# A mixture-of-experts layer: x1 dispatched without a normalised copy, 5 MB of expert 1 loaded ahead of the routing, w2 with four rows per partition

**Profiler page.** How to read it: one execution, slowest core, us unless ns; L and a number is a source line. 1 busy time by engine, 2 the same in 40 slices (tenths; PEclk the granted TensorE clock), 3 DMA queues, 4 the chain that set the end, 5 groups by cost and what they waited for, 6 DMA issues and landing times.

```text
span 1384.3 us, 20630 instructions
## 1 busy us (share of the span) xinstructions
PE 1306.0 (94%) x8039; PEld 748.6 (54%) x8039; DVE 503.4 (36%) x1125; ACT 151.6 (11%) x305; POOL 124.6 (9%) x225
## 2 busy tenths in 40 slices
PE   6999999989999999999999989999999999999996
PEld 4777787767776554444444444444444444444442
DVE  2223799995025322222222222322222322222222
ACT  1012343003116000000000000000000000000000
POOL 0000009940000000000000000000000000000000
PEclk9999999999999999999999999999999999999998
DMA  9953142173334999999999999999999999999993
GB/s 347 316 194 111 43 160 84 60 268 122 122 125 187 370 426 426 425 424 425 424 426 427 425 425 425 424 425 426 426 425 424 425 425 425 426 426 416 426 425 121
DMA packets 68222, 458.70 MB, mean 331 GB/s; under 512 B 11835, under 2 KB 14357, under 8 KB 35534
## 3 DMA queue, kind: packets, MB, share of 16 engines
q1 hardware_dynamic: 55765, 440.54, 77.0%
q10 hardware_dynamic: 8105, 13.08, 2.8%
q0 software_dynamic: 4320, 4.65, 1.0%
HBM read 464.03 MB, written 8.18 MB: 341 GB/s over the span
## 4 chain that ended last, share of the span: by engine, by line
PE 52%; DMA 46%; issue 1%; DVE 1%; ACT 0%; SPq 0%; ACTq 0%; DVEq 0%
DMA wbuf<-in_w 45%; PE bank L704 13%; PE bank L1005 13%; PE bank L836 9%; PE bank L973 4%; PE bank L1032 3%; PE bank L677 3%; PE bank L650 3%; DMA x_sb<-in_x_prompt 1%; PE bank L922 1%; PE bank L978 0%; PE bank L944 0%; PE bank L719 0%; PE bank L759 0%; PE bank L893 0%
## 5 line engine op out<-in xcount | busy, mean ns | idle before, releaser
L1005 PE MATMUL bank<-wbuf,reg 128*64 128x256 f32 x3968 | 464.3, 384 | 45.6 <-DMA wbuf<-in_w 43.8
L1005 PEld LDWEIGHTS bank<-wbuf,reg 128*64 128x64 f32 x3968 | 273.8, 137 | 283.2 <-issue 96.3
L1091 DVE TENSOR_TENSOR x_sb<-x_sb,bank 128x512 f32<-128x512 f32 (+1 forms) x260 | 166.7, 684 | 265.6 <-PE bank L973 261.5
L1032 PE MATMUL bank<-wbuf,reg 128*64 128x512 f32 x992 | 223.6, 598 | 0.5 <-ACT reg L622 0.5
L704 PE MATMUL bank<-reg,wbuf 128*128 128x288 f32 x768 | 190.1, 406 | 0.0
L704 PEld LDWEIGHTS bank<-reg,wbuf 128*128 128x128 f32 x768 | 144.4, 190 | 38.2
L1032 PEld LDWEIGHTS bank<-wbuf,reg 128*64 128x64 f32 x992 | 66.4, 136 | 155.8 <-issue 135.6
L973 PE MATMUL bank<-reg 64*128 64x512 f32 x496 | 139.8, 642 | 1.1 <-DVE reg L1447 1.1
L836 PE MATMUL bank<-reg,wbuf 128*128 128x288 f32 x512 | 126.8, 409 | 3.8 <-issue 3.8
L1192 DVE SCALAR_TENSOR_TENSOR reg<-reg,small 128x256 f32<-128x256 f32 x348 | 122.8, 429 | 0.0
L836 PEld LDWEIGHTS bank<-reg,wbuf 128*128 128x128 f32 x512 | 97.9, 192 | 31.1 <-issue 4.1
(11 more groups left out here) (204 smaller groups left out, 537.1 us busy)
## 6 DMA issues: line engine op xcount, KB each, us to landing
wbuf<-in_w SPq DMA_DIRECT2D x186, 2048.0 KB, 24.6
wbuf<-in_w_in SPq DMA_DIRECT2D x28, 1024.0 KB, 11.8
wbuf<-in_w_out SPq DMA_DIRECT2D x16, 1024.0 KB, 10.1
x_sb<-in_x_prompt ACTq DMA_DIRECT2D x4, 1024.0 KB, 6.1
h_rows<-reg ACTq DMA_DIRECT2D x2, 1024.0 KB, 4.7
out<-x_sb SPq DMA_DIRECT2D x4, 512.0 KB, 4.2
reg<-in_cache_k ACTq DMA_DIRECT2D x1, 1024.0 KB, 14.4
x_sb<-in_cache_v ACTq DMA_DIRECT2D x1, 1024.0 KB, 12.0
```

The lines of the kernel that those rows point to most:

```text
L1005: ins = pe.matmul(bank[b][BLK * half_:BLK * half_ + BLK, 0:256], xw[:, 2 * (k % 8) + k // 8, :], w[:, k, 256 * half_:256 * half_ + 256], s ...
L1032: ins = pe.matmul(bank[2 + part_][BLK * half_:BLK * half_ + BLK, :], hT[:, c % 2, c // 2, :], w[:, c, 1024 * half_ + 512 * part_:1024 * ha ...
L1091: return dve.tensor_tensor(out, a, b, ALU.add)
```

**Timings so far.**

- median of 3 runs: 1388.48 us (1385.91 to 1388.5)
- profiled execution, its own time: 1386.47 us
- span of its profile: 1384.3 us
- TensorE matmul busy: 1306.0 us (94%)
- TensorE weight load busy: 748.6 us (54%)
- VectorE busy: 503.4 us (36%)
- ScalarE busy: 151.6 us (11%)
- GpSimd busy: 124.6 us (9%)
- HBM read: 464.03 MB, 341 GB/s over the span
- chain of waits that ended last: TensorE 52%, DMA 46% (expert weights 45%)

**Reference program.**

```python
def hybrid_layer(x, ...):
    n = rms_norm(x, norm1_g)
    ...                                               # conv and attention groups
    x = x + jnp.concatenate([c, o], axis=-1) @ w_out  # "x1" in the kernel
    h2 = rms_norm(x, norm2_g).reshape(B * T, D_MODEL)
    y = x + hier_moe(h2, w_rg, b_rg, w_re, b_re, w1, w3, w2).reshape(B, T, D_MODEL)

def hier_moe(x2, w_rg, b_rg, w_re, b_re, w1, w3, w2):
    # top-1 of 4 groups, then top-2 of the 8 experts in that group; gate = p_group * p_expert
    ...
    def run_block(args):
        rows, e = args
        xb = x_pad[rows]
        hdn = jax.nn.silu(xb @ w1[e]) * (xb @ w3[e])  # w1, w3: 2048 x 512
        return hdn @ w2[e]                            # w2: 512 x 2048
    ...                                               # gated outputs are summed per token
```

**Patch.**

- The normalised copy is gone. x1 itself goes to DRAM and into the matmuls; each token's reciprocal RMS is carried through the table of slots and applied where the hidden vector is formed (as the scale of Silu, and beside w3's result).
- Step 0's tokens come out of one selecting matmul that has x1 as the stationary operand, so that they arrive transposed; later steps transpose the gathered tokens by 32 small matmuls in place of 8 transposes.
- Steps 0 and 1 are always experts 0 and 1, and the second and later blocks of any expert come behind all first blocks. 5 MB of expert 1 (w1 and a quarter of w3) go ahead of the step table into a region of their own; w1 of step 2 is then fetched ahead of the rest of expert 1's weights.
- w2 is laid out with four neighbouring rows per partition, so that a half of it is 16 KB in a row per partition in place of twice 8 KB; w1's and w3's columns are read with stride four to match.

```diff
+STATIC = 2
...
-        h2 = view(reg, 0, 3, D)
-        x1T = view(reg, 3 * D, KT, T)
-        o = 3 * D + KT * T
-        lT = view(reg, o, T)
+        next_w = [reg[:, CK * GC * at:CK * GC * (at + size)] for at, size in ((0, 2), (2, 2), (4, 1))]
+        o = 5 * CK * GC
+        x1T = view(reg, o, KT, T)
...
+            def weights(b, e, c, size):
+                if b < 2:
+                    src = (w1, w3)[b][bass.ds(e, 1)].rearrange("o (p k) n -> p (o k n)", k=KT)
+                    return src[:, CK * GC * c:CK * GC * (c + size)]
+                return w2[bass.ds(e, 1)].rearrange("o (p c) n -> p (o c) n", p=P)[:, c:c + size, :]
+
             def expert(b, e, free):
 
                 for c in range(0, NCH, 2):
                     free(c + 1)
-                    if b < 2:
-                        src = (w1, w3)[b][bass.ds(e, 1)].rearrange("o (p k) n -> p (o k n)", k=KT)
-                        src = src[:, CK * GC * c:CK * GC * c + 2 * CK * GC]
-                        dst = view(wbuf[b], c * CK * GC, 2 * CK * GC)
-                    else:
-                        src = w2[bass.ds(e, 1)].rearrange("o (c p) n -> p (o c) n", p=P)[:, c:c + 2, :]
-                        dst = view(wbuf[b], c * CK * GC, 2, D)
-                    sp.dma_start(dst, src).then_inc(w_in_sem[b][c], 16)
+                    dst = view(wbuf[b], c * CK * GC, 2 * CK * GC) if b < 2 else view(wbuf[b], c * CK * GC, 2, D)
+                    sp.dma_start(dst, weights(b, e, c, 2)).then_inc(w_in_sem[b][c], 16)
+
+            def freed(b, count):
+
+                def free(c):
+                    sp.wait_ge(w_free[b][c] if c < NCH - 1 else (h1_ps, h3_ps, ye_ps)[b], count)
+                return free
 
             for b, done, count in ((2, yh_ps, KT), (0, y_ps, 12), (1, y_ps, KT)):
                 sp.wait_ge(done, count)
                 expert(b, 0, lambda c: None)
+
+            sp.wait_ge(yt_ps, 4)
+            sp.wait_ge(outs, OUTS_MIX)
+            for i, (b, c, size) in enumerate(((0, 0, 2), (0, 2, 2), (1, 0, 1))):
+                sp.dma_start(next_w[i], weights(b, 1, c, size)).then_inc(next_in[i], 16)
             sp.wait_ge(steps_ready, 1)
             n = step_count(sp)
-            with sp.Fori(1, NSTEP) as s:
+            with sp.If(2 < n):
+                e = sp.value_load(steps_i[0:1, 2:3], min_val=0, max_val=NE - 1)
+                sp.wait_ge(w_free[0][1], 1)
+                sp.dma_start(view(wbuf[0], 0, 2 * CK * GC), weights(0, e, 0, 2)).then_inc(w_in_sem[0][0], 16)
+                sp.wait_ge(h1_ps, 1)
+                sp.dma_start(view(wbuf[0], 2 * CK * GC, 2 * CK * GC), weights(0, e, 2, 2)).then_inc(w_in_sem[0][2], 16)
+            freed(1, 1)(1)
+            sp.dma_start(view(wbuf[1], CK * GC, CK * GC), weights(1, 1, 1, 1)).then_inc(w_in_sem[1][0], 16)
+            freed(1, 1)(3)
+            sp.dma_start(view(wbuf[1], 2 * CK * GC, 2 * CK * GC), weights(1, 1, 2, 2)).then_inc(w_in_sem[1][2], 16)
+            expert(2, 1, freed(2, 1))
+            with sp.If(2 < n):
+                e = sp.value_load(steps_i[0:1, 2:3], min_val=0, max_val=NE - 1)
+                for b in (1, 2):
+                    expert(b, e, freed(b, 2))
+            with sp.Fori(3, NSTEP) as s:
                 with sp.If(s < n):
                     e = sp.value_load(steps_i[0:1, bass.ds(s, 1)], min_val=0, max_val=NE - 1)
-                    for b in range(3):
-                        expert(b, e, lambda c: sp.wait_ge(w_free[b][c] if c < NCH - 1 else (h1_ps, h3_ps, ye_ps)[b], s))
+                    expert(0, e, lambda c: sp.wait_ge(w_free[0][c], s - 1) if c < NCH - 1 else sp.wait_ge(h1_ps, s))
+                    for b in (1, 2):
+                        expert(b, e, freed(b, s))
...
+            rows = x1_rows.rearrange("t (h c) -> (t h) c", h=2)
+            pool.wait_ge(x1_stored, 48)
...
+            for i, (t0, nt) in enumerate(TILES):
+                act.dma_start(x1_rows[t0:t0 + nt, :], x3[0:nt, i, :]).then_inc(x1_stored, 16)
...
-            act.wait_ge(h2_rec, 1)
-            act.wait_ge(outs, OUTS_MIX)
-            act.wait_ge(x1_part, 12)
-            for i, (t0, nt) in enumerate(TILES):
-                act.activation(h2[0:nt, i, :].rearrange("t (k p) -> t k p", k=KT),
-                               x3[0:nt, i, :].rearrange("t (p k) -> t k p", k=KT), ACT.Copy,
-                               scale=misc[0:nt, 13 + i:14 + i]).then_inc(h2_ready, 1)
-                act.wait_ge(h2_ready, i + 1)
-                act.dma_start(h2_rows[t0:t0 + nt, :], h2[0:nt, i, :]).then_inc(h2_stored, 16)
...
-                act.activation(h1s, bk(0, 256), ACT.Silu).then_inc(h1_sb, 1)
-
-            tokens_out(0, 0, xd_a)
-            tokens_out(0, 1, xd_v)
+                act.activation(h1s, bk(0, 256), ACT.Silu, scale=rstd_of[:, bass.ds(s, 1)]).then_inc(h1_sb, 1)
+
+            act.wait_ge(rows_ready, 1)
...
-            for i in range(8):
-                pe.matmul(bk(7, 512), ones, row[:, 0:512], start=True, stop=True)
+            for q in range(4):
+                pe.matmul(bank[7][32 * q:32 * q + 32, :], ident[0:TS, 0:TS], x3[0:TS, 2, 512 * q:512 * q + 512],
+                          start=True, stop=True, skip_group_check=True)
+            for i in range(5):
+                pe.matmul(bk(6, 512), ones, row[:, 0:512], start=True, stop=True)
...
-            for q in range(4):
-                pe.matmul(bank[7][32 * q:32 * q + 32, :], ident[0:TS, 0:TS], x3[0:TS, 2, 512 * q:512 * q + 512],
-                          start=True, stop=True, skip_group_check=True)
...
+            def dispatch():
+
+                pe.wait_ge(window_ready, 3)
+                for k in range(KT):
                     for i, (t0, nt) in enumerate(TILES):
-                        for half_ in range(2):
-                            at = 1024 * half_ + 512 * part_
-                            ins = pe.matmul(bank[4 + part_][BLK * half_:BLK * half_ + BLK, :], window[0:nt, i, :],
-                                            h2[0:nt, i, at:at + 512], start=(i == 0), stop=(i == 2))
-                    ins.then_inc(xd_ps, 1)
+                        ins = pe.matmul(bk(4 + k // 8, BLK, at=BLK * (k % 8)),
+                                        x3[0:nt, i, :].rearrange("t (p k) -> t k p", k=KT)[:, k, :], window[0:nt, i, :],
+                                        start=(i == 0), stop=(i == 2))
+                    if k % 8 == 7:
+                        ins.then_inc(xw_ps, 1)
 
             def turn_tokens(s):
-                for part_, done in ((0, xd_a), (1, xd_v)):
-                    if isinstance(s, int) and s == 0:
-                        pe.wait_ge(done, 1)
-                    elif part_ == 0:
-                        pe.wait_ge(gathered, 16 * s)
-                        pe.wait_ge(sum_sb, 4 * s)
-                    for j in range(4):
-                        c = 4 * part_ + j
-                        ins = turn(bk(4 + part_, P, at=P * j), xd[:, P * c:P * c + P])
-                    ins.then_inc(xw_ps, 1)
+                pe.wait_ge(gathered, 16 * s)
+                pe.wait_ge(sum_sb, 4 * s)
+                pe.matmul(bank[4][0:BLK, 0:1], ones[:, 0:BLK], row[:, 0:1], start=True, stop=True)
+                for k in range(KT):
+                    for h in range(2):
+                        own = slice(BLK * h, BLK * h + BLK)
+                        ins = pe.matmul(bank[4 + k // 8][own, BLK * (k % 8):BLK * (k % 8) + BLK],
+                                        xd[own, :].rearrange("t (p k) -> t k p", k=KT)[:, k, :], ident[own, own],
+                                        start=True, stop=True)
+                    if k % 8 == 7:
+                        ins.then_inc(xw_ps, 1)
...
-                    w = view(wbuf[b], 0, KT, GC)
                     pe.wait_ge(hg_ready, s + 1)
                     for c in range(NCH):
-                        if c % 2 == 0:
-                            pe.wait_ge(w_in_sem[b][c], base + 16 * s)
+                        first = isinstance(s, int) and s == 1
+                        own = first and (b, c) in ((0, 0), (0, 1), (0, 2), (0, 3), (1, 0))
+                        if own:
+                            i = c // 2 if b == 0 else 2
+                            if c % 2 == 0:
+                                pe.wait_ge(next_in[i], 16)
+                            w = next_w[i].rearrange("p (k n) -> p k n", n=GC)
+                        elif first and (b, c) == (1, 1):
+                            pe.wait_ge(w_in_sem[1][0], base + 16)
+                        elif c % 2 == 0:
+                            pe.wait_ge(w_in_sem[b][c], base + 16 * s if b or isinstance(s, int) else base - 16 + 16 * s)
+                        if not own:
+                            w = view(wbuf[b], 0, KT, GC)
                         for k in range(CK * c, CK * c + CK):
+                            w_k = w[:, k % (2 * CK) if own else k, :].rearrange("p (q j) -> p j q", j=NCH)
                             for half_ in range(2):
```

(153 more changed lines are left out.)

**Estimate beforehand.** The prediction took the DMA queue to bound the kernel, 29.5 us a step at 426 GB/s. Its terms, -3 us for early transfer and +3 us for small records, summed to 0, giving 1388 us, between 1379 and 1398.

**Effect.** The kernel now needs 37.3% more time.

| | before | after |
|---|---|---|
| median | 1388.22 us (1385.91 to 1388.5, 4 runs) | 1904.76 us (1903.19 to 1906.83, 4 runs) |
| span of the profile | 1384.3 us | 1904.1 us |
| TensorE matmul busy | 1306.0 us (94%) | 1869.2 us (98%) |
| HBM read | 464.03 MB | 464.03 MB |

The changed kernel is slower: the ratio is 1.3727, with a 95% interval of 1.3703 to 1.3751, or 516.5 us. The bytes read are the same, so the time is not one of more transfers.

The account below looks back on a forecast made before the run.

Parts of the forecast that it names:

- The long w2 rows: Weight transfers: the queue runs at one rate in all phases of a step, so longer w2 rows gain nothing visible.
- the strongest way to a slower kernel: w1 and w3 matmuls: stride-four reads lengthen them by 20%, 3 us a step, about 1480 us; chance of slower 0.36.
- its sum: Whole kernel: -3 us from the early transfer plus 3 us from small records in steps 1 and 2 give 0.
- TensorE has slack in a step: Expert steps: TensorE needs 27.9 us against the queue's 29.5 us, some 1.6 us to spare, but is behind in first steps.
- Turning the gathered tokens: Each step: 64 small records (2.9 us) replace 1.1 us of transposes, +1.8 us; about 3 us lost in steps 1 and 2.
- The start of the experts: Dispatch: 96 records at 90 ns take 8.6 us; with three fewer warm-up matmuls, step 0 starts at about the same time.
- The early 5 MB: First steps: 12.3 us of transfer moved early, nearly all handed back waiting some 9 us for buffers; about 3 us survive.

**Why the prediction was wrong.**

**The main cause.** The change makes TensorE read w1's and w3's columns with stride four, so that each element of the moving operand lies 16 bytes behind the last. This doubles those matmuls: 64 records of w3 took 14.71 us in the changed kernel and 7.13 before. With contiguous columns again (and w2 laid out as before) and everything else of the change kept, the kernel took 1438.69 us in place of 1904.76, so 466 of the 516.5 us go with the layout. The same layout put alone into the kernel before brought that from 1387.53 to 1798.18 us, 411 us. The long w2 rows are not what costs: with them kept and the columns read with stride two, the kernel took 1460.25 us.

**What the prediction did with it.** It forecast no change, 1388 us, with a range of 1379 to 1398 us. It named stride-four reads as the strongest way to a slower kernel, but at 20% on these matmuls and about 1480 us, and the 20% stood on no row. The mechanism was the right one; the step that failed is that its sum held nothing for it. That term measured 2 x 7.5 = 15 us a step. None of the rows that it worked from had a moving operand read at a stride, so they set no bound on the price. With a doubling as the bound they would have told the size: TensorE's step of 27.9 us becomes 27.9 + 15 = 43 us, and 30 steps add about 400 us, as the layout alone in the kernel before did. (Its 15.4 us for w1 and w3 counted 136 records; the 128 of a step took 4 x 1.95 + 7.13 = 14.9 us.)

The Trainium skill (SBUF — State Buffer, Specifications (TRN2)) says that SBUF has lines of 16 bytes and wants at least two hits on a line for full bandwidth. The runs agree nearly: with stride two, two elements to a line, w3 took 7.47 us, 5% over contiguous; with stride four, one element to a line, 14.71 us. The two prices are measured; that lines are the reason is the account of the Trainium skill.

**TensorE has slack in a step.** True of the kernel before, and the forecast's 1.6 us was even too little. It took 29.5 us for the queue's step, from the bytes of the weights alone. In the timeline before, two w2 in a row (start us, us, TensorE line) with the queue as the bound:

```profile
1000.13 7.25 PE L1032 MATMUL bank<-wbuf,reg 128*64 128x512 f32 x32
...
1030.33 7.24 PE L1032 MATMUL bank<-wbuf,reg 128*64 128x512 f32 x32
```

The queue's step was 30.2 us, so TensorE's 27.9 us left 2.3. Where the missing 0.7 us stand: the first half of w1 landed 5.56 us after the half before it (median of the steps from 790 us on), the others 4.90 to 4.97. But slack that is a few per cent of a step hides only a few per cent. With the stride in place TensorE was busy for 400 of 400 us (from 600 to 1000 us), and the queue sank from 426 to 277 GB/s.

**Turning the gathered tokens.** Forecast at 2.9 us for the 64 small records against 1.1 us for the transposes before, a step 1.8 us longer for TensorE. The records took 3.76 us, and with contiguous columns TensorE's step was 2.9 us longer: 30.8 us, above the queue's 30.2, where the forecast's 27.9 + 1.8 = 29.7 us would have stayed under it. So TensorE stayed the bound throughout. Putting the eight transposes of before back on top brought 1403.27 in place of 1438.69 us: the small records cost 35 us of the 516.5. Each early step, where TensorE was the bound even with the transposes, lost 2.9 us, and each later one 0.6. The forecast scaled from 45 ns a record, a mean over records that stream 128 columns and others that stream 32; and the new records load their columns at a stride of 64 bytes. Which of the two made the size wrong was not tried.

**The start of the experts.** Forecast unchanged, by 96 records of 90 ns. In the changed kernel the dispatch took 26.84 us, 280 ns a record, and step 0 started 21.4 us later. The rows below are of the changed kernel with contiguous columns, whose dispatch took 26.85 us from 440.13 us on. First windows of the dispatch's matmuls (window in us; its length, matmul and weight-load busy us with counts; clock, DMA share and GB/s of the window), then the timeline of its first six records, and of eight records just before that load 128 contiguous columns:

```profile
440.00:442.00 2.00, 1.87 (x8) 1.73 (x8) 1.00 0.96 410
442.00:444.00 2.00, 2.00 (x9) 1.76 (x9) 0.53 1.01 426
446.00:450.00 4.00, 4.00 (x15) 3.41 (x15) 0.50 0.00 0
...
440.13 1.65 PE L959 MATMUL bank<-reg,x_sb 128*128 128x64 f32 x6 [0.26 <-DVE reg L1389]
...
429.47 1.08 PE L934 MATMUL bank<-cst,reg 128*128 128x36 f32 x8
```

The granted clock was 1.00 at first and fell to 0.50, its lower level of 1.2 GHz, while TensorE was busy without a gap. The lower clock explains little of the 26.85 us: the first six records, at 1.00, took 1.65 us up to the end of the last, 275 ns each, and the mean of all 96 is 280 ns. The loads are of x1 at a stride of 64 bytes, and the eight records with contiguous columns took 1.08 us, 135 ns each, at a clock of 1.00. So the stride is the likely reason for a doubling here too; that it is what makes the records long was not tried by itself. The kernel before held a hint: its transposes of x1 load at this stride as well, at a median of 196 ns a load, where its other transposes took 140.

**The early 5 MB.** Forecast: worth 12.3 us of transfer, of which about 3 would survive, since buffers come free at TensorE's pace. The mechanism held. With the change made to read contiguous columns and to turn tokens by the eight transposes of before (1403.27 us), the queue is the bound again; there about 4.3 us survived, with 0 to 9 us inside the noise, and the queue idled for 8.4 us from 500 to 520 us, waiting for buffers. The 3 us themselves stood on no row: in the kernel before, the half of w3 that the forecast took was issued at 490.23 us and landed 14.4 us later, where one issued to an idle queue took 7.4 us, so the queue was some 7 us behind, not 3. In the changed kernel itself TensorE is the bound of the steps, and the lead cannot show.

**Together.** Taken off in this order, 466 us for the layout, 35 us for the small records, and 16 us for the late start less what is left of the lead: 517 us, where 516.5 were measured. With the layout put in first it is 411 us, and all the rest 106.

**The long w2 rows.** Forecast to gain nothing visible. In no run with long rows was the queue the bound, so it was not measured directly, but the kernel before bounds it. There w2's halves came in two rows of 8 KB per partition and those of w1 and w3 in one of 16 KB. In its steps from 790 us on, a half of w2 landed 4.96 to 4.97 us after the half before it (medians), and a second half of w1 or a half of w3 4.90 to 4.91 us. If longer rows brought w2's halves to 4.90 us, that would save 0.13 us a step, by this estimate some 4 us in 31 steps.

**What to carry to other kernels.**

A layout that makes a transfer's rows longer is paid for where the data is read. Before moving a permutation from the transfer into an engine's access pattern, look at the distance in bytes between the elements that the reader then gets: for a float32 moving operand, 16 bytes doubled the matmuls here and 8 bytes cost 5%. If a permutation is wanted, stride two gave the same 16 KB rows. A price for which the trace has no row belongs into the sum with a bound, not at nothing. And an early transfer only counts where buffers, not bytes, allow the queue to run on.

**What the runs showed of the hardware.**

- A float32 moving operand of 128 x 256 at a stride of 16 bytes took 14.7 us for 64 records, at 8 bytes 7.47 us, contiguous 7.13 us.
- The granted clock made no difference that shows to the matmuls at a stride of 16 bytes: the first 80 of the changed kernel took 18.39 us, 230 ns each, with the clock at 0.50 from 470 to 474 us and at 1.00 from 475 us on, and 64 of a late step at 1.00 took 14.71 us, 230 ns each too. With contiguous columns the first 80 took 11.31 us, 141 ns each, part of them at 0.50, against 7.13 / 64 = 111 ns at 1.00.
- 96 records that load 128 columns of x1 at a stride of 64 bytes and stream 64 columns took 26.84 us, 280 ns each; the granted clock fell to 0.50 during them and came back during the first expert matmuls.
- The DMA share read 1.00 at 415 GB/s in a kernel that TensorE bounded; the GB/s, not the share, told that the queue was not at its limit of 425.
